# HGRN's value panel by seven block products, the rotary exchange issued by GpSimd, the RG-LRU input scaling later, half a reciprocal on ScalarE

## What was changed

- The panel `ID` (HGRN's values) joins `SEVEN`: nine panels by seven block products instead of eight, and its two dense tiles go. Its place among the pieces on TensorE is kept; the panels behind it shift by one number, the retention scores now stand ahead of the transposes of its values, and VectorE and ScalarE get its sums, evictions and outputs.
- The eight transfers that exchange the halves of the retention keys and queries are issued by GpSimd instead of ScalarE, after `ml_ps out`.
- `lru_decay` (scaling of the RG-LRU input) and `lru_gain` move from ahead of `merge(5)` to behind `keys(2, 1, "ret_dv")`, and ScalarE's square root for them from ahead of the exchange to behind `ml_ac sd`.
- In `forget`, 1/(1 + e) of the second half is computed by ScalarE as exp(-ln(1 + e)), the first half stays a reciprocal on VectorE.

```diff
 ORDER = (FD, QD, KB, QB, XA, VB, KC, QC, ID, VC, GA, GD, GC, OB)
-SEVEN = (4, 5, 6, 7, 9, 10, 11, 12)
+SEVEN = (4, 5, 6, 7, 8, 9, 10, 11, 12)
 N_SEVEN = len(SEVEN)
 DENSE = tuple(panel for panel in range(len(ORDER)) if panel not in SEVEN)
-DENSE_SLOT = {0: 0, 1: 1, 2: 0, 3: 1, 8: 2, 13: 0}, {0: 0, 1: 1, 2: 5, 3: 0, 8: 2, 13: 0}
-SEVEN_BUF = (0, 1, 0, 1, 1, 0, 1, 0)
+DENSE_SLOT = {0: 0, 1: 1, 2: 0, 3: 1, 13: 0}, {0: 0, 1: 1, 2: 5, 3: 0, 13: 0}
+SEVEN_BUF = (0, 1, 0, 1, 0, 1, 0, 1, 0)
...
@@ -702,6 +702,13 @@
                 if l == 0:
                     for e in range(NE):
                         pool.dma_start(XG[CAP * e:CAP * e + CAP, :], tab[0:CAP, 0:D]).then_inc(S["xg_zeroed"], 16)
+                pool.wait_ge(*mark("ml_ps", "out", l))
+                for i, (tile_at, landed) in enumerate(((KC, S["swap_k_in"]), (QC, S["swap_q_in"]))):
+                    pool.wait_ge(*ev(tile_at + 1, l))
+                    for block in range(0, P, HD // 2):
+                        other = block ^ HD // 2
+                        pool.dma_start(rotmp[i][block:block + HD // 2], proj[other:other + HD // 2, tile_at:tile_at + 2]
+                                       ).then_inc(landed, 16)
...
@@ -1232,7 +1232,7 @@
                 seven(3, 3, 7)
                 need("hg_dv", "m5")
                 level(6, A_)
-                tile_piece(16, 0, 3)
+                seven(4, 0, 2)
...
                 end(last, "ml_ps", "pstate")
                 sample_states(B_, 0, VM_ML, 1, "ml_ps")
-                tile_piece(16, 3, 8)
+                seven(4, 2, 4)
                 need("hg_dv", "m6")
                 level(7, A_)
                 need("ml_dv", "pstate")
                 level_sample(C_)
-                proj_tile(17)
-                seven(4, 0, 2)
+                seven(4, 4, 7)
+                seven(5, 0, 2)
                 need("hg_dv", "m7s")
                 head_mean(C_, Y_ML, "ml_ps")
-                seven(4, 2, 3)
-                need("ml_dv", "states")
-                values(B_, ID)
+                seven(5, 2, 3)
                 need("ret_dv", "rot_q")
                 need("hg_dv", "m7")
                 end(scores(A_, QC, KC, 0), "ret_ps", "s01")
                 need("ml_dv", "ctr")
                 scores(C_, QC, KC, 1)
                 end(sample_scores(C_, QC, KC), "ret_ps", "s23")
+                need("ml_dv", "states")
+                values(B_, ID)
                 value_rows(B_, ID, "hg_ps")
-                seven(4, 3, 7)
+                seven(5, 3, 7)
                 need("hg_ac", "vt")
                 need("hg_dv", "hk")
...
                 need("ml_ac", "sq")
                 head_var(C_, SQ_ML, "ml_ps")
-                seven(5, 0, 3)
+                seven(6, 0, 3)
...
                 value_rows(A_, VC, "ret_ps")
-                seven(5, 3, 7)
+                seven(6, 3, 7)
                 need("hg_dv", "c1")
...
@@ -1972,6 +1972,10 @@
                 tile(1)
                 need("hg_dv", "kneg")
                 end(f(k_hg, k_hg, ACT.Exp), "hg_ac", "kexp")
+                need("hg_ac", "kexp")
+                end(f(b_hg[:, 1], k_hg[:, 1], ACT.Ln, bias=1.0), "hg_ac", "klog")
+                need("hg_ac", "klog")
+                end(f(b_hg[:, 1], b_hg[:, 1], ACT.Exp, scale=-1.0), "hg_ac", "ksig")
                 tile(2)
...
-                need("lru_dv", "decay")
...
                 need("ml_ps", "out")
                 end(f(Y_ML, PS[:, 4:6, 0:T], ACT.Copy), "ml_ac", "y")
                 seven(3, 2)
-                need("lru_dv", "om")
-                end(f(om_[:, :, 0:WC], om_[:, :, 0:WC], ACT.Sqrt, scale=-0.25), "lru_ac", "sqrt")
-                for i, (tile_at, landed) in enumerate(((KC, S["swap_k_in"]), (QC, S["swap_q_in"]))):
-                    act.wait_ge(*ev(tile_at + 1, l))
-                    for block in range(0, P, HD // 2):
-                        other = block ^ HD // 2
-                        act.dma_start(rotmp[i][block:block + HD // 2], proj[other:other + HD // 2, tile_at:tile_at + 2]
-                                      ).then_inc(landed, 16)
-                tile(16)
+                seven(4, 0)
                 need("hg_dv", "ends")
                 need("hg_dv", "l6")
                 f(XB[0], b_hg, ACT.Exp)
                 f(XB[1], XB[1], ACT.Exp)
                 f(GE[:, :, 0:1], b_hg[:, :, SEQ - 1:SEQ], ACT.Exp)
                 end(f(GE[:, :, 1:1 + NB], b_hg[:, :, SEQ + DSEQ - 1:T:DSEQ], ACT.Exp), "hg_ac", "ends")
-                tile(17)
-                seven(4, 0)
+                seven(4, 1)
+                seven(4, 2)
+                seven(5, 0)
                 values(4, 2, "hg_ac")
                 need("ml_dv", "ctr")
                 need("hg_ps", "L6")
                 end(f(SQ_ML, Y_ML, ACT.Square), "ml_ac", "sq")
-                seven(4, 1)
-                seven(4, 2)
+                seven(5, 1)
+                seven(5, 2)
                 need("hg_ps", "keys")
                 f(KTK[:, 0, 0:2, :], PS[:, 4, :].rearrange("p (t c) -> p t c", t=2), ACT.Copy)
                 end(f(SAMPLE_KEYS[0], PS[:, 5, 0:HD], ACT.Copy), "hg_ac", "keys")
-                seven(5, 0)
+                seven(6, 0)
                 need("ml_dv", "vs")
                 end(f(SD_ML, SD_ML, ACT.Sqrt, bias=VAR_FLOOR), "ml_ac", "sd")
+                need("lru_dv", "om")
...
@@ -2557,10 +2555,12 @@
                     if l == 0:
                         series_on(11, 9)
                     need("hg_ac", "kexp")
-                    link(ts(b_, k_, 1.0, None, AD))
-                    link(v.reciprocal(b_, b_))
+                    link(ts(b_[:, 0], k_[:, 0], 1.0, None, AD))
+                    link(v.reciprocal(b_[:, 0], b_[:, 0]))
                     for p in range(2):
                         c = 2 * l + p
+                        if p:
+                            need("hg_ac", "ksig")
                         link(stt(k_[:, p], k_[:, p], LC[:, 8 + c:9 + c], b_[:, p], M, M))
                         last = ts(b_[:, p], b_[:, p], LC[:, 8 + c:9 + c], LC[:, 4 + c:5 + c], M, AD)
...
@@ -2744,14 +2744,14 @@
                     decay_const()
                 panel_outputs(2)
                 panel_sums(3)
-                lru_decay()
                 chunk_ends()
-                lru_gain()
                 merge(5, 2)
                 operands(6)
                 mlstm_outputs()
+                panel_sums(4, (0, 1))
                 merge(6, 2)
                 panel_outputs(3)
+                panel_sums(4, (2, 3))
                 mlstm_pstate()
                 mlstm_states()
                 merge(7, 2)
@@ -2763,13 +2763,16 @@
                 rotate(1, QC, "rot_q")
                 end(tt(QH[:, 1], proj[:, QC:QC + 2, SEQ:T], tb("retinter"), M), "ret_dv", "qs")
                 center(6, Y_ML, "ml_dv")
-                panel_sums(4)
+                panel_outputs(4)
+                panel_sums(5)
                 weights(2, 0, "ret_dv", "w01")
                 weights(6, 1, "ret_dv", "w23")
-                panel_sums(5)
+                panel_sums(6)
                 keys(2, 1, "ret_dv")
+                lru_decay()
+                lru_gain()
                 mlstm_spread()
-                panel_outputs(4)
+                panel_outputs(5)
                 need("hg_ps", "c0")
                 end_wait(cp(SC0[:, :, :], PS[:, 4, 0:P].rearrange("p (a v) -> p a v", a=2)), "hg_dv", "c0")
                 head_rstd(RR_ML, SD_ML, "ml_dv")
@@ -2779,21 +2782,21 @@
                 end(last, "hg_dv", "c1")
                 lru_scan()
                 head_scale(6, Y_ML, "mlstm_norm_g", "ml_dv")
-                panel_sums(6, (0, 1))
-                panel_outputs(5)
-                panel_sums(6, (2, 3))
...
```

More of the change, by code:

```diff
@@ L112 @@
              "c0 c1 states rr n",
-    "hg_ac": "kexp qtanh ln z0 z1 z2 z3 z4 z5 z6 ends vt keys y sq sd",
+    "hg_ac": "kexp klog ksig qtanh ln z0 z1 z2 z3 z4 z5 z6 ends vt keys y sq sd",
     "ret_ps": "s01 s23 keys vt out pstate states mean var rb",
@@ L537, in _ @@
                 sp.wait_ge(*seven_group("sx_pe", l, 2, 2))
-                dense_in(8)
+                seven_in(4)
                 sp.wait_ge(*seven_group("sx_pe", l, 3, 2))
-                seven_in(4)
+                seven_in(5)
                 sp.wait_ge(*mark("ml_ps", "states", l))
                 refill(5, ("out", l, 3), w_out[l][3])
-                sp.wait_ge(S["in_ps"], N_IN * l + dense(2 * 8 + 1) + 1)
-                seven_in(5)
                 sp.wait_ge(*seven_group("sx_pe", l, 4, 2))
@@ L549, in _ @@
                 sp.wait_ge(*seven_group("sx_pe", l, 6, 2))
+                seven_in(8)
+                sp.wait_ge(*seven_group("sx_pe", l, 7, 2))
                 dense_in(13)
-                sp.wait_ge(*seven_group("sx_pe", l, 7, 2))
+                sp.wait_ge(*seven_group("sx_pe", l, 8, 2))
                 for u in range(3):
@@ L851, in proj_tile @@
                     if cols[-1].stop == T:
[L852 to L858, removed]
```

(42 more changed lines are left out.)

## The computation

```python
# x: (tokens, 1024), w_in: (1024, 14 panels of 256 columns + 8 gates)
xa, ga, qb, kb, vb, ob, ib, fb, qc, kc, vc, gc, qd, fd, id_, gd = split(x @ w_in[l])
# RG-LRU: xc = conv(xa); r, ig = sigmoid gates of xc
log_a = -8 * r * softplus(-lam); a = exp(log_a)
u = sqrt(-expm1(2 * log_a)) * (ig * xc)          # h_t = a_t h_{t-1} + u_t
# retention: q, k = rotary(qc), rotary(kc), causal scores with a fixed decay
# HGRN2: value id_, query silu(qd), and from the forget panel fd
k = (1 - lb) * sigmoid(-fd)
log_g = log(lb + (1 - lb) * sigmoid(fd))         # decay of each channel
```

## Where the time went without the edit

| | before |
|---|---|
| median of 3 runs | 979.9 us (979.84 to 980.01) |
| the profiled execution's own time | 980.52 us |
| its span | 978.6 us |
| TensorE matmul busy | 962.9 us, 98% |
| VectorE busy | 488.6 us, 50% |
| ScalarE busy | 195.2 us, 20% |
| GpSimd busy | 82.4 us, 8% |
| chain that ended last | TensorE 92%, VectorE 5%, ScalarE 2%, issue 1% |
| mean granted TensorE clock | 0.995 of full speed |

### One profiled run, no edit

One profiled execution on the slowest core, in us unless ns is written; L12 is line 12 of the kernel. 1 busy time (PEld: TensorE's weight loads), 2 busy tenths in 40 slices (PEclk: granted clock), 3 DMA queues, 4 the chain that ended last, 5 costly groups with the idle time before them and its releaser, 6 DMA issues.

```text
span 978.6 us, 24212 instructions
## 1 busy us (share of the span) xinstructions
PE 962.9 (98%) x10924; PEld 755.0 (77%) x10924; DVE 488.6 (50%) x999; ACT 195.2 (20%) x414; POOL 82.4 (8%) x105
## 2 busy tenths in 40 slices
PE   9999999999999999999999999999999999999995
PEld 6797887999999999997988888555565656556542
DVE  5897983755566654269879866320101201010125
ACT  1434351221111100044343423300000000000001
POOL 1110033400000000000000200410000020000020
PEclk9999999999999999999999999999999999999998
DMA  9437258224453155201242499799999999999973
GB/s 363 153 103 268 101 183 345 83 87 173 172 205 133 46 204 218 107 17 71 87 154 92 167 373 384 304 345 400 401 422 395 422 391 417 423 423 422 423 279 114
DMA packets 37500, 241.46 MB, mean 247 GB/s; under 512 B 5008, under 2 KB 8144, under 8 KB 17680
## 3 DMA queue, kind: packets, MB, share of 16 engines
q1 hardware_dynamic: 27280, 216.69, 55.7%
q0 software_dynamic: 6432, 19.43, 5.6%
q10 hardware_dynamic: 3680, 3.74, 1.2%
HBM read 228.60 MB, written 13.07 MB: 247 GB/s over the span
## 4 chain that ended last, share of the span: by engine, by line
PE 92%; DVE 5%; ACT 2%; issue 1%; ACTq 0%; DVEq 0%
PE ps L778 70%; PE ps L1426 15%; PE ps L1534 6%; PE ps L781 1%; PE ps L1363 1%; ACT overlay L1883 1%; DVE overlay L2561 0%; ACTq L2038 0%; ACT x L1883 0%; ACT up_slots L1883 0%; ACT L1883 0%; DVE tables L3133 0%; DVE x L2329 0%; DVE overlay L2324 0%; DVE up_slots L2587 0%
## 5 line engine op out<-in xcount | busy, mean ns | idle before, releaser
L778 PE MATMUL ps<-up_slots,mix_or_moe 128*32 128x352 f32 (+2 forms) x3248 | 237.0, 451 | 0.1
L778 PEld LDWEIGHTS ps<-up_slots,mix_or_moe 128*32 128x32 f32 (+2 forms) x3248 | 123.1, 111 | 108.0 <-issue 9.3
L778 PE MATMUL ps<-x,up_slots 128*128 128x144 f32 (+3 forms) x832 | 151.9, 336 | 0.0
L778 PEld LDWEIGHTS ps<-x,up_slots 128*128 128x128 f32 x832 | 125.2, 190 | 23.4 <-issue 7.1
L778 PE MATMUL ps<-overlay,tables 128*32 128x256 f32 (+2 forms) x1952 | 114.5, 377 | 0.3 <-DVE overlay L2318 0.3
L778 PEld LDWEIGHTS ps<-overlay,tables 128*32 128x32 f32 (+2 forms) x1952 | 78.8, 112 | 32.0 <-issue 0.8
L3172 DVE TENSOR_TENSOR mix_or_moe<-mix_or_moe,ps 128x352 f32<-128x352 f32 x24 | 11.2, 516 | 179.1 <-PE ps L778 179.1
L1426 PE MATMUL ps<-overlay,up_slots 128*128 128x144 f32 x704 | 91.7, 286 | 0.6 <-DVE overlay L2948 0.3
L1426 PEld LDWEIGHTS ps<-overlay,up_slots 128*128 128x128 f32 x704 | 88.3, 190 | 1.1 <-issue 0.8
L778 PE MATMUL ps<-up_slots 128*128 128x144 f32 (+2 forms) x960 | 79.5, 257 | 0.5 <-DVE up_slots L2594 0.5
L778 PE MATMUL ps<-overlay,up_slots 128*128 128x128 f32 (+3 forms) x528 | 78.2, 308 | 0.0
(11 more groups left out here) (375 smaller groups left out, 956.8 us busy)
## 6 DMA issues: line engine op xcount, KB each, us to landing
up_slots<-in_moe_w SPq DMA_DIRECT2D x64, 1408.0 KB, 20.5
overlay<-in_moe_w SPq DMA_DIRECT2D x21, 1536.0 KB, 23.4
up_slots<-in_ffn_w SPq DMA_DIRECT2D x30, 1024.0 KB, 6.9
up_slots<-in_w_in SPq DMA_DIRECT2D x27, 1024.0 KB, 5.5
up_slots<-in_w_out SPq DMA_DIRECT2D x8, 1024.0 KB, 7.1
overlay<-in_moe_w SPq DMA_DIRECT2D x7, 1024.0 KB, 23.3
mix_or_moe<-in_states POOLq DMA_DIRECT2D x6, 512.0 KB, 5.0
expert_tokens<-in_shape_tables POOLq DMA_DIRECT2D x8, 384.0 KB, 8.3
```

Of the source, the lines that this page charges most:

```text
L778: return pe.matmul(o, lhsT, rhs, start=start, stop=stop)
```

## Expected

TensorE was taken to bound both mixing parts, so its saved work and new waits both count. The sum was 979.9 + 2.5 + 0.6 = 983.0 us, 8 in 10 between 979.2 and 985.5.

## On the chip

The edit cost 0.66% of the run time.

The changed kernel took 986.21 us (median of 4 runs, 986.13 to 988.6), the kernel before beside it 979.95 us (979.84 to 980.69). The ratio is 1.0066 with a 95% interval of 1.0054 to 1.0077: slower by 6.3 us.

A forecast was written before the change was run, and what follows sets the result against it.

The forecast's parts named there:

- 2.5 us were forecast: Mixing parts of both layers: each layer put at 1 to 1.5 us net slower, entered in the sum as 2.5 us.
- 0.6 was forecast: Start of layer 1: about 1 us of waiting for the tile eviction, less 0.5 us; entered as 0.6 us.
- VectorE has to do more before `c1`, `c1` ends near 121.4 us, and TensorE waits 1.2 us for it.: Behind the rotary part: panel outputs (1.8 us) and RG-LRU passes (2.4 us) delay `c1` from 117.8 us, past 1.9 us slack.
- The panel's 4.5 us are VectorE's trouble.: HGRN's value panel: four weight sums and six combinations cost VectorE some 4.5 us a layer; room ahead hides the sums.
- The block products save at most 0.8 us a layer.: HGRN's value panel on TensorE: block products instead of dense tiles save at most 0.8 us a layer, 1.6 in all.
- The rotary part ends up to 1 us earlier.: Mixing part, VectorE: the earlier exchange lets the rotary part end up to 1 us sooner.
- The values of HGRN cost another wait of 0.7 us.: Mixing part: TensorE waits some 0.7 us for HGRN's values, partly the same time as the 1.2 us wait for `c1`.
- Layer 1 waits about 1 us for the tile eviction and gets 0.5 us back.: Half reciprocal: 3.4 us more on ScalarE delays eviction to 442.9 us, wanted 442.0; 0.5 us less later waiting for this chain.
- On the other side the time is 978.6 us.: Strongest opposite case: VectorE keeps its slack at `c1` and the values, the full 1.6 us is saved.

## Looking back

### Why the prediction was wrong

The direction was right and the size was not: 983.0 us was forecast, with 985.5 us as its upper end, and 986.2 us measured.

The main cause of the measured outcome is where the RG-LRU scaling and gain now stand: 2.4 us of VectorE ahead of the outputs of the retention value panel, which TensorE transposes next. TensorE waited 1.78 us for them in each layer. With those two steps moved behind the outputs, and nothing else changed, these waits were gone and the mixing parts of the two layers took 1.79 and 1.80 us less; the kernel took 982.48 us instead of 986.21. The place is full because the ninth block panel works there too: with that panel alone made dense again, and the RG-LRU steps left where the change put them, the kernel took 983.32 us, 1.36 and 1.35 us less in the mixing parts and 1.00 us less ahead of the dense channel mixer. Each undoing alone gives back more than half of what the traces show the change to cost (3.59 and 3.71 of 6.42 us), so the two harm together and the two amounts cannot be added.

Between fixed points of the two traces the change costs 4.3 us in the mixing parts where 2.5 us were forecast, 1.15 us between them where 0.6 was forecast, and 0.96 us ahead of the dense channel mixer where nothing was. Point by point, with `c1` for VectorE's last step of HGRN's prompt state:

- *VectorE has to do more before `c1`, `c1` ends near 121.4 us, and TensorE waits 1.2 us for it.* This is the step that failed. The extra passes and the late outputs were right, the consumer was not. Between them and `c1` TensorE needs the values of retention, written by the same outputs. They were ready at 115.75 us and wanted at about 114.1; so the wait was there, and 1.78 us long. `c1` was ready at 119.08 and its products began only at 120.82, after that wait. I had looked at one waiting product and not at the one ahead of it in TensorE's order. The error was 0.6 us a layer. The time of `c1` was wrong as well: measured from the level products it came 2.1 us later than before (77.09 instead of 74.98 us), where 3.6 us were forecast, as the rotary part ended earlier and an idle time of VectorE of 0.93 us, ahead of `c1` in the kernel before, was gone. And 121.4 us would have been 1.7 us behind TensorE's 119.7, not 1.2.
- *The panel's 4.5 us are VectorE's trouble.* In part. With the panel dense again and the rest of the change kept, 1.29 of the 1.78 us stayed. With the panel in blocks and the passes behind the outputs, the mixing parts took 0.14 us (layer 0) and 0.57 us (layer 1) more than in the kernel before. That is what panel, exchange and later passes cost together; no run has the panel dense with the passes placed so, and the panel's own price is not shown apart.
- *The block products save at most 0.8 us a layer.* Measured from waits and stretches: in layer 0 waits of TensorE grew by 2.46 us (0.43, 0.68 and 1.78 against 0.43) and the stretch by 1.93; in layer 1 by 2.89 and 2.37. So 0.53 and 0.52 us were saved. The bound held, but the sum behind it leaned on its upper end.
- *The rotary part ends up to 1 us earlier.* In layer 0 it ended 1.34 us earlier, measured from the level products (58.96 instead of 60.30 us), but TensorE came to it earlier too: it waited 0.43 us there as before, and in layer 1 0.43 us where it had not waited. That wait had no term. *The values of HGRN cost another wait of 0.7 us.* They did: 0.68 us in each layer.
- *Layer 1 waits about 1 us for the tile eviction and gets 0.5 us back.* The wait was 1.26 us. The later wait of 0.48 us was gone, and yet next to nothing came back: from the dense channel mixer to the level products of layer 1 it took 1.15 us more (261.35 instead of 260.20 us). The table load for the logarithms of that chain, behind the delayed evictions on ScalarE, began at 446.22 us; in the kernel before it began at 443.18, which is 445.24 when shifted by the 2.06 us by which layer 1 began later; that this is what ate the rest was read from the traces and not tested apart. With the whole reciprocal on VectorE again this part took 260.20 us, the time of the kernel before, so the 1.15 us are the half reciprocal's. The term was 0.6, it measured 1.15. In layer 0 the half reciprocal gained nothing: from the first tile's eviction to the level products it took 28.59 us with it and 28.58 without.
- *Nothing outside the edited parts was priced.* Missed: 0.96 us ahead of the dense channel mixer, where nothing was edited. In the changed kernel one more small add of VectorE fell behind an add of GpSimd and took 2.38 us instead of 0.50, as the last section shows. With GpSimd's add held back until VectorE had written the second residual, on top of the RG-LRU steps moved behind the outputs and the whole reciprocal back on VectorE, that part took 84.39 us, against 85.48 without the hold and 84.45 in the kernel before.
- *On the other side the time is 978.6 us.* The sum of its terms is another: 979.9 less 1.6 is 978.3 us, or 978.9 with the 0.6 us of layer 1.

Taken in this order the parts are 3.59 us (place of the passes), 1.15 us (table loads), 0.96 us (adds) and 0.71 us (what stays in the mixing parts), together 6.41 of the 6.42 us between the traces; with the panel taken first the shares would be others. With the passes moved behind the outputs, the whole reciprocal back and GpSimd's sum shifted, and the block panel kept, the kernel took 980.44 us, ratio 1.0006 (0.9997 to 1.0015). Against TensorE, GpSimd's add began 0.43 us earlier after the change, and only 0.14 us earlier with the panel dense again, where the wait did not come. What in the panel moves it was not followed up.

### What to carry to other kernels

When work moves later on an engine, go through every consumer of what now stands behind it, in the consumer's own order: the first one waits, and it may not be the one whose slack looked smallest. A block scheme that takes 0.5 us from the busiest engine and gives 4.5 us to another pays only where that other engine has the time at that place, and two pieces of work that each fit there may not fit together. A shorter reciprocal bought with two table loads has to be weighed against whatever ScalarE does next for others.

### What the runs showed of the hardware

An add of VectorE on 128 x 288 float32 with both inputs in SBUF took 0.46 to 0.50 us when it began with or ahead of a GpSimd add of 128 x 1024 (2.35 us), and 2.3 to 2.6 us when that add was running as it began; it then ended about 0.3 us after the GpSimd add did. In the eight traces VectorE was first by 0.00 to 0.14 us or second by 0.10 to 0.32 us, so a tenth or two decided it. VectorE's add began 0.14 us before GpSimd's in the kernel before and 0.50 us was its time; in the changed kernel it began 0.29 us after and took 2.38 us:

```profile
170.71 0.50 DVE L2298 TENSOR_TENSOR overlay<-overlay,x 128x288 f32<-128x288 f32 x1
170.85 2.57 POOL L671 TENSOR_TENSOR up_slots<-up_slots 128x1024 f32<-128x1024 f32 x1
```

```profile
171.53 2.36 POOL L671 TENSOR_TENSOR up_slots<-up_slots 128x1024 f32<-128x1024 f32 x1
171.82 2.38 DVE L2296 TENSOR_TENSOR overlay<-overlay,x 128x288 f32<-128x288 f32 x1
```

VectorE's pass ahead of it, with one input in PSUM, took 0.75 us in both kernels beside a running GpSimd add (from 171.03 us in the changed kernel, beside the add from 169.22 to 171.57). The Trainium skill (SBUF — State Buffer, section "SBUF: two separate sides") says that the two engines share a pair of ports under an exclusive lock, which a VectorE operation with two SBUF inputs takes against a GpSimd operation that reads SBUF. The traces agree in both respects: 2.38 us for the add with two SBUF inputs behind GpSimd's, 0.75 us for the pass with one.

A wait of TensorE was followed by a lower clock once and not in the other traces: in one execution, with the exchange issued by ScalarE, TensorE waited 1.78 us, worked at a granted clock of 1.00 for about 1.2 us and then at 0.50 (1.2 GHz) for some 3.4 us, which made that part 1.7 us longer. The same wait at the same place in the changed kernel's trace left the clock at 1.00.
